# Input-gate projections moved from the attention tail to the recurrent preparation, with elementwise steps moved between VectorE, ScalarE and GpSimd

### What does this kernel compute?

```python
RWKV_COLS = (RWKV_WIDTH, RWKV_WIDTH, RWKV_WIDTH, RWKV_WIDTH, DECAY_RANK, ICL_RANK)
DSA_COLS = (DSA_WIDTH, HEAD_DIM, HEAD_DIM, IDX_HEADS * IDX_DIM, IDX_DIM, IDX_HEADS, DSA_WIDTH)
DIL_COLS = (DIL_WIDTH, DIL_WIDTH, DIL_WIDTH, DIL_WIDTH)
...
    def step(state, inp):
        r_t, w_t, k_t, v_t, kk_t, a_t = inp
        sa = jnp.einsum('bhvk,bhk->bhv', state, -kk_t)
        state = (state * w_t[:, :, None, :]
                 + sa[..., None] * (kk_t * a_t)[:, :, None, :]
                 + v_t[..., None] * k_t[:, :, None, :])
        return state, jnp.einsum('bhvk,bhk->bhv', state, r_t)
```

### Which lines change?

In the script the three `gate` entries (five chunks) and their activations `gact` move from the end of the layer into the preparation of the recurrence, ahead of `rows 2 0`; all `rows` entries follow later, and the attention part has no projections left. Recurrent steps that had been split into more `yield`s are joined (43 steps become 41). Three products of 768 elements (`g`, `bq`, `rq`) and the four operations that set up `Um` go from VectorE to GpSimd. The scaling of the eight attention probabilities (`P`) goes from ScalarE to VectorE. `FT` is placed over `H`, the score buffers get space of their own, and `rs` no longer shares space with the gates. The memory load of the sync engine is counted from the item that is now the layer's last.

```diff
-            if j.turn == "A" and "times" not in j.more:
+            if j.turn == "A":
                 for p, l in j.scales():
                     v.tensor_scalar(p, p, l, None, MUL).then_inc(*put("attn_v", ("P", j.id)))
...
-        if s == 2 and (j.turn == "V" or "times" in j.more):
+        if s == 2 and j.turn == "V":
...
+            mh = Map(0)
+            self.FT = mh(9 * S, "p (c t) -> p c t", c=9)
...
-                   cols 5, zout 4, R, cols 6, mix 4, R, rows 2 0, zout 5, mix 5, R, rows 2 1, zout 6, mix 6, R, rows 2 2, R, rows 2 3, R, R,
-                   rows 3 0, rout 2, R, rows 3 1, R, R, rows 3 2, ropei, R, rows 3 3, R, rows 0 0, rout 3, FTi, R, R, rows 0 1, R, sel 1 0,
-                   rows 0 2, R, sel 1 1, sel 0 0, rows 0 3, R, R, sel 1 2, sel 0 1, rows 1 0, rout 0, R, sel 1 3, sel 0 2,
-                   rows 1 1, R, R, sel 1 4, sel 0 3, rows 1 2, R, sel 1 5, rows 1 3, R, R, sel 0 4, rout 1, gate 0, ropeq, R,
-                   sel 1 6, sel 0 5, FT, R, sel 0 6, R"""
+                   cols 5, zout 4, R, cols 6, mix 4, R, gate 0, zout 5, mix 5, R, gate 1, zout 6, mix 6, R, gate 2, gact 0, R,
+                   rows 2 0, gact 1, R, rows 2 1, gact 2, R, rows 2 2, R, rows 2 3, R, rows 3 0, rout 2, R, rows 3 1, ropei, R, rows 3 2, R,
+                   rows 3 3, FTi, R, rows 0 0, rout 3, R, rows 0 1, sel 1 0, R, rows 0 2, sel 1 1, sel 0 0, R, rows 0 3, sel 1 2, sel 0 1, R,
+                   rows 1 0, rout 0, sel 1 3, sel 0 2, R, rows 1 1, sel 1 4, sel 0 3, R, rows 1 2, sel 1 5, R, rows 1 3, sel 0 4, R,
+                   rout 1, sel 1 6, ropeq, R, sel 0 5, FT, R, sel 0 6, R"""
...
-        lists = [both("dil", 1, 0), both("dil", 0, 1) + [[("part", 5, 3)]], both("dsa", 1, 3), both("dsa", 0, 4),
-                 [[("gate", 1)], [("gate", 2), ("gact", 0)], [("gact", 1)], [("gact", 2)]]]
+        lists = [both("dil", 1, 0), both("dil", 0, 1) + [[("part", 5, 3)]], both("dsa", 1, 3), both("dsa", 0, 4)]
...
-        v.tensor_tensor(g_, g_, m.tmp, MUL).then_inc(*put("rwkv_v", ("g", l)))
...
-        v.tensor_tensor(m.bq, m.bq, m.E2, MUL).then_inc(*put("rwkv_v", ("bq", l)))
...
-        v.tensor_tensor(m.kr[:, :, 1, :], r_, m.cs, MUL).then_inc(*put("rwkv_v", ("rq", l)))
...
+        yield
+        q.wait_ge(*got("sg g", l))
+        g_.tensor_tensor(gate, gate, m.tmp, MUL).then_inc(*put("rwkv_g", ("g", l)))
+        yield
+        for _ in range(4):
+            yield
+        q.wait_ge(*got("b", l))
+        q.wait_ge(*got("e2", l))
+        g_.tensor_tensor(m.bq, m.bq, m.E2, MUL).then_inc(*put("rwkv_g", ("bq", l)))
+        yield
+        q.wait_ge(*got("e1", l))
+        q.wait_ge(*got("z", l, 2))
+        g_.tensor_tensor(m.kr[:, :, 1, :], r_, m.cs, MUL).then_inc(*put("rwkv_g", ("rq", l)))
+        yield
+        for _ in range(7):
+            yield
+        for b in range(2):
+            us = slice(6 * b, 6 * b + 6)
+            q.wait_ge(*got("M", l, "b", b, 1))
+            q.wait_ge(*got("prep pe", l))
+            g_.tensor_tensor(m.Um[:, us, :], m.Mb[:, us, 0:64], bc(C("level0t"), 1, 6), MUL).then_inc(*put("rwkv_g"))
+            q.wait_ge(*own("rwkv_g"))
+            g_.tensor_tensor(m.Um[:, us, :], bc(I64, 1, 6), m.Um[:, us, :], SUB).then_inc(*put("rwkv_g", ("U", l, 0, b)))
...
-                if c0 == 0:
-                    q.wait_ge(*got("rope", ("L", l)))
-                else:
+                if c0:
                     q.wait_ge(*got("gd", l, c0 - 2))
```

More of the change, by code:

```diff
@@ L145, in __init__ @@
         self.index, self.width, self.items, self.offset = index, 0, [], 0
-N_R, R_LOOP_END = 43, 39
+N_R, R_PREP, R_LOOP, R_LOOP_END, R_ATTN = 41, 14, 27, 37, 39
 JOBS = {("dil", 1): (0, 1), ("dil", 0): (2, 3), ("dsa", 1): (4, 5), ("dsa", 0): (6, 7)}
@@ L837, in __init__ @@
             az = Map(self.ztat)
-            flat = lambda x: x.rearrange("p c t -> p (c t)")
-            sms, pts = [flat(self.kq), flat(self.kk)] + az.some(2, 768), m.some(2, 768) + az.some(2, 768)
-            self.FT = m(9 * S, "p (c t) -> p c t", c=9)
+            sms, pts = m.some(2, 768), m.some(2, 768)
+            sms, pts = sms + az.some(2, 768), pts + az.some(2, 768)
             gat = m.at
@@ L854, in __init__ @@
             self.Y = Map(XTat).parts(8)
-            mm_(S)
-            self.rs = self.gd[:, 4, :]
+            self.rs = mm_(S)
             self.sq = mm_.some(4, 512, "p (c t) -> p c t", c=2)
@@ L955, in rwkv_pe @@
             pe.matmul(ps[:, 0:256], BONES, m.tmp[:, j, :], start=True, stop=True).then_inc(*put("rwkv_pe", ("kk2 sum", l, j)))
-        yield
-        yield
         yield
@@ L1214, in rwkv_v @@
         yield
-        q.wait_ge(*got("sg g", l))
-        v.tensor_tensor(g_, g_, m.tmp, MUL).then_inc(*put("rwkv_v", ("g", l)))
         yield
@@ L1236, in rwkv_v @@
         v.tensor_tensor(m.kr[:, :, 0, :], m.kk, m.sg, MUL).then_inc(*put("rwkv_v", ("kkq", l)))
-        q.wait_ge(*got("b", l))
-        q.wait_ge(*got("e2", l))
-        v.tensor_tensor(m.bq, m.bq, m.E2, MUL).then_inc(*put("rwkv_v", ("bq", l)))
         yield
@@ L1250, in rwkv_v @@
                 .then_inc(*put("rwkv_v", ("rk", l)))
-        yield
         q.wait_ge(*own("rwkv_v"))
         v.tensor_tensor(m.kq, m.kq, m.E2, MUL).then_inc(*put("rwkv_v", ("kq", l)))
-        q.wait_ge(*got("e1", l))
-        v.tensor_tensor(m.kr[:, :, 1, :], r_, m.cs, MUL).then_inc(*put("rwkv_v", ("rq", l)))
         yield
@@ L1282, in rwkv_v @@
         yield
[L1283 to L1289, removed]
         yield
@@ L1380, in rwkv_g @@
         m = lm[l]
-        gate = m.zm[:, 9:12, :]
-        for _ in range(30):
+        r_, gate = m.zm[:, 0:3, :], m.zm[:, 9:12, :]
+        yield
[21 more added lines that the diff above has]
+            g_.tensor_tensor(m.Um[:, us, :], bc(I64, 1, 6), m.Um[:, us, :], SUB).then_inc(*put("rwkv_g", ("U", l, 0, b)))
+        yield
+        for _ in range(12):
             yield
@@ L1545, in layer_v @@
                 q.wait_ge(*own("proj_v"))
+                q.wait_ge(*got("gd", l, 4))
                 rope_v(v, q, ("I", l), m.zt[:, :, 1152:1536], 12, 32, 4, "r8c", "r8s", *m.SQ3)
@@ L2640, in _ @@
         eng.dma_start(lm[0].PT, dr["pT"].rearrange("p (l c t) -> p l c t", l=2, c=2)).then_inc(*land("ple", ("p",)))
-        n_mem = where[known.at_items["gate", 1, 4]][0].index + 3 if tiles else 3
+        n_mem = where[known.at_items["rows", 1, 1]][0].index + 3 if tiles else 3
         for n in range(3, len(tiles)):
```

### What does the profiler show before the change?

One profiled execution on the slowest core, in us unless ns is written; L12 is line 12 of the kernel. 1 busy time (PEld: TensorE's weight loads), 2 busy tenths in 40 slices (PEclk: granted clock), 3 DMA queues, 4 the chain that ended last, 5 costly groups with the idle time before them and its releaser, 6 DMA issues.

```text
span 1372.0 us, 24899 instructions
## 1 busy us (share of the span) xinstructions
PE 1160.4 (85%) x10397; PEld 1074.9 (78%) x10397; DVE 945.4 (69%) x1719; ACT 697.7 (51%) x1256; POOL 118.1 (9%) x126
## 2 busy tenths in 40 slices
PE   6799866888898669679967799997979869999796
PEld 6688765888787659577845799996978849999696
DVE  5687955666879646676768668886548475788752
ACT  5642256546432465545437655655434464656541
POOL 2000000110000002240000011110011001011100
PEclk9899987989999869889959999998988979999898
DMA  8332110344321005424410244544524304445450
GB/s 333 102 112 91 63 62 22 116 171 143 123 96 65 32 10 183 146 90 176 173 62 1 82 162 160 181 168 170 197 103 162 123 1 142 148 172 185 142 181 31
DMA packets 24448, 167.55 MB, mean 122 GB/s; under 512 B 2704, under 2 KB 2832, under 8 KB 8592
## 3 DMA queue, kind: packets, MB, share of 16 engines
q1 hardware_dynamic: 24336, 165.96, 34.7%
HBM read 164.90 MB, written 1.05 MB: 121 GB/s over the span
## 4 chain that ended last, share of the span: by engine, by line
PE 41%; DVE 34%; ACT 17%; issue 5%; DMA 1%; POOL 1%; POOLq 0%; DVEq 0%; SPq 0%; ACTq 0%
DVE WL L381 8%; PE ps L427 8%; PE ps L422 7%; PE ps L424 7%; DVE ARENA L2029 5%; ACT WH L368 4%; DVE FR L381 4%; PE ps L445 3%; PE ps L453 2%; PE ps L447 2%; ACT ARENA L745 2%; ACT FR L368 2%; PE ps L643 2%; DVE ARENA L2021 2%; ACT L484 1%
## 5 line engine op out<-in xcount | busy, mean ns | idle before, releaser
L381 DVE TENSOR_TENSOR WL<-raw,WH 128x1024 fp32r<-128x1024 f32 (+4 forms) x225 | 263.0, 1189 | 145.9 <-ACT WH L368 145.5
L422 PE MATMUL ps<-FR,WH 128*128 128x256 f32 x1248 | 310.9, 289 | 29.8 <-ACT WH L368 14.3
L424 PE MATMUL ps<-FR,WH 128*128 128x256 f32 x1248 | 307.0, 286 | 2.4 <-POOL FR L501 0.9
L368 ACT ACTIVATE WH<-raw 128x1024 fp32r<-128x1024 f32 (+4 forms) x225 | 217.7, 989 | 120.5 <-PE ps L427 77.4
L422 PEld LDWEIGHTS ps<-FR,WH 128*128 128x128 f32 x1248 | 244.5, 196 | 36.3 <-ACT WH L368 11.8
L424 PEld LDWEIGHTS ps<-FR,WH 128*128 128x128 f32 x1248 | 244.0, 196 | 6.0 <-POOL FR L501 2.1
L422 PE MATMUL ps<-FR,FR 128*128 128x256 f32 x680 | 170.8, 288 | 8.7 <-ACT FR L497 7.3
L427 PE MATMUL ps<-FR,WL 128*128 128x256 f32 x1248 | 172.5, 281 | 0.3 <-DVE WL L381 0.3
L424 PE MATMUL ps<-FR,FR 128*128 128x256 f32 x680 | 169.9, 287 | 0.9 <-DVE FR L501 0.7
L381 DVE TENSOR_TENSOR FR<-raw,FR 128x1024 fp32r<-128x1024 f32 (+2 forms) x100 | 117.4, 1193 | 76.3 <-ACT FR L368 76.3
L427 PEld LDWEIGHTS ps<-FR,WL 128*128 128x128 f32 x1248 | 158.6, 193 | 0.6 <-DVE WL L381 0.6
(11 more groups left out here) (308 smaller groups left out, 1790.6 us busy)
## 6 DMA issues: line engine op xcount, KB each, us to landing
raw<-wst_in SPq DMA_DIRECT2D x121, 1024.0 KB, 5.0
raw<-wst_in SPq DMA_DIRECT2D x17, 896.0 KB, 4.6
raw<-wst_in SPq DMA_DIRECT2D x11, 768.0 KB, 4.4
raw<-wst_in SPq DMA_DIRECT2D x4, 968.0 KB, 4.7
raw<-wst_in SPq DMA_DIRECT2D x2, 912.0 KB, 4.6
cst<-cst_in SPq DMA_DIRECT2D x1, 1681.0 KB, 15.4
X<-xT_in SPq DMA_DIRECT2D x2, 512.0 KB, 6.4
ARENA<-memT_in SPq DMA_DIRECT2D x1, 1024.0 KB, 4.8
```

Source lines behind the costliest of these rows:

```text
L368: a.activation(hi[:, 0:cols], src, ACT.Copy).then_inc(*put("split_hi", ("hi", i)))
L381: v.tensor_tensor(lo[:, 0:cols], src, hi[:, 0:cols].bitcast(F32), SUB).then_inc(*put("split_lo", ("lo", i)))
L422: pe.matmul(out, hv[:, k, :], src.hi[:, c, :], start=k0 == 0 and k == ks[0], stop=False)
L424: pe.matmul(out, hv[:, k, :], src.lo[:, c, :], start=False, stop=False)
```

### How long did it take before?

| what | value |
|---|---|
| median of 3 runs | 1369.4 us |
| profiled execution | 1373.83 us, span 1372.0 us |
| TensorE matmul busy | 1160.4 us (85%) |
| VectorE busy | 945.4 us (69%) |
| ScalarE busy | 697.7 us (51%) |
| GpSimd busy | 118.1 us (9%) |
| chain that ended last | PE 41%, DVE 34%, ACT 17%, issue 5% |

### What did the forecast say?

It took the tail as bound by waits between engines and the preparation by VectorE's recurrence steps and weight splits. Two layers at 7 us lost early and 10 us won in the tail gave -6 us: 1363 us, range 1347 to 1385 us.

### Faster or slower?

Run time went up by 0.86%.

The changed kernel takes 1381.95 us (median of 4 runs, 1379.48 to 1385.2) against 1370.52 us, a ratio of 1.0086 with a 95% interval of 1.0065 to 1.0107: 11.4 us slower. The forecast was 1363 us and faster.

What follows compares the result with a forecast made beforehand.

Steps and rivals of the forecast that it cites:

- The early loss: Preparation of the recurrence: three more gate chunks per layer ahead of `rows`, put at a loss of 7 us per layer.
- 3.6 us of splits: Preparation: VectorE's weight splits for three more chunks per layer, 3 x 1.19 = 3.6 us.
- 3 us of gate products: Preparation: the gate products cost VectorE some 3 us more per layer.
- 3 us of relief: Preparation: three products moved to GpSimd relieve VectorE of some 3 us.
- 2 to 3 us of waits: Preparation: VectorE waits in script order for each gate chunk, taken at 2 to 3 us.
- TensorE's 8.3 us: Preparation: TensorE's time for the three added chunks, expected to fit partly in its 6.6 us of idle time.
- The tail: End of each layer, no engine full: 5.5 + 3.8 + 2 = 11 us less, some 10 us realised.
- three table loads of 1.28 us: Tail: with the gate's sigmoids gone the exponential table stays loaded; three loads on the chain fall away, 3.8 us.
- +7 - 10 us: Per layer: 7 us lost early, 10 us won in the tail; over two layers 2 x (7 - 10) = -6 us.
- The probability scaling: Tail: scaling the attention probabilities on VectorE saves perhaps 0.5 us.
- GpSimd's products: Preparation: a 768-element product takes about 2.1 us on GpSimd, ahead of TensorE's transposes; three relieve VectorE of some 3 us.
- The way to the other side: Full projection stage gains 8.3 us plus 4 us waits; tail returns 7: 10.6 us more, 1380 us; slower overall 0.35.

### Why was the prediction wrong?

The measured outcome, 11.4 us slower (1381.95 against 1370.52 us), has two causes. The main one is the place of the gate chunks: in the preparation they pushed the `rows` projections behind the recurrence's first transposes, into a stretch in which TensorE is already full. The new script alone (the order of the entries, the joined steps and the memory layout, with the products and `Um` back on VectorE and the probability scaling back on ScalarE) made the kernel 6.1 us slower (1376.67 us, ratio 1.0050, 1.0033 to 1.0067). The second cause is the move of the probability scaling to VectorE. It cost 5.0 us on the kernel before, 5.4 us on top of the new script alone (1382.03 us), and 2.8 us in the complete change (1379.16 us without it). Adding GpSimd's part (three products and the set-up of `Um`) to the other two changed nothing that the medians show (1381.95 against 1382.03 us).

**The early loss (the step that failed).** The prediction put the early loss at 7 us per layer, because the chunks would partly fit in TensorE's 6.6 us of idle time. Its own terms come to more: 3.6 us of splits and 3 us of gate products less 3 us of relief, 2 to 3 us of waits and 2.1 us for GpSimd's product are 7.7 to 8.7 us, before any of TensorE's 8.3 us is counted. The new script alone lengthened the stretch from the recurrence's norm (the matmuls that sum the squared keys) to the rotary embedding from 95.2 to 107.5 us in layer 0, by 12.3 us, and by 11.5 us in layer 1. In the trace of the complete change it was 14.8 and 13.0 us longer. With the new script alone TensorE's busy time in this stretch of layer 0 rose by 8.8 us, about the full price of three chunks, and its idle time rose from 5.9 to 9.3 us. The chunks did not enter the idle time; they took the place of the `rows` pieces that had filled part of it. In the kernel before, the first low-part matmuls of `rows` started at 70.2 us, 9.3 us after the norm, and four of the 16 pieces ran ahead of the transposes. In the new script all 16 run behind the transposes, from 82.2 us on, where TensorE is busy for 78.59 of 79.0 us. Ahead of the transposes TensorE waits 4.3 us for a split of weights, where it had waited 4.2 us for another VectorE result before, so that wait is no part of the loss.

The order is what made this stage longer. With the same joined steps and memory layout, but `rows` first again and all chunks late, the stretch from the first transpose to the last piece of `rows` fell from 77.6 to 67.2 us. With three chunks late and the `rows` still behind the transposes it stayed at 77.8 us, while TensorE stood idle for 11.9 us ahead of it. Neither placement won the time back: these two kernels took 1377.0 and 1382.01 us. In the first the tail grew by 3.8 and 3.2 us against the kernel before, and TensorE ran at a lower granted clock there (0.77 and 0.80 against 0.83 and 0.85).

**The tail (right in size for the script, not for the whole change).** The prediction took 11 us of matmuls, table loads and small steps out of the tail and expected some 10 us of it back. With the new script alone, the tail from the rotary embedding to the layer's last group of three high parts fell from 66.4 to 56.4 us in layer 0 and from 65.6 to 57.3 us in layer 1. It counted three table loads of 1.28 us as saved; six became one. In the trace of the complete change the tail gave back only 3.6 and 7.4 us. The sum of the script alone is thus some +12 - 9 us per layer and not +7 - 10 us.

**The probability scaling (wrong sign).** The prediction saved 0.5 us with it. On the kernel before, this move alone cost 5.0 us (ratio 1.0035, 1.0017 to 1.0054). It was sized by how long an instruction takes and not by where it stands: VectorE executes it ahead of the recurrence's next state step, which began 2.5 us later in layer 0 (194.68 against 192.18 us), while ScalarE had done the scaling beside that step. The two scalings of 768 elements took 1.45 and 1.16 us there beside GpSimd's operations, against 0.62 us where GpSimd was idle. In the complete change they took 0.62 us each, and the two of 384 elements stood beside GpSimd and took 1.18 and 0.96 us against 0.42 us. How much of the cost is the place and how much the slower instruction was not measured apart, and the traces of this move alone show 1.4 and 2.3 us in the two tails, 3.7 of the 5.0 us.

**GpSimd's products (mechanism missed, small here).** The prediction counted 3 us of relief for VectorE and about 2.1 us for a product of 768 elements. The two products took 2.45 and 2.80 us, and two splits of weights beside them took 5.58 us instead of 2.35 us, so the relief was used up by VectorE's own slower instructions. In the old script this part alone cost 10.9 us (ratio 1.0081, 1.0057 to 1.0106), partly because TensorE waited and ran its next matmuls at a granted clock of 0.54. On top of the new script alone it lengthened the stretch from the norm to the last piece of `rows` by only 1.9 and 1.7 us per layer. In both scripts TensorE waits for VectorE at that place; why the old script pays more is only argued from the clock.

**The way to the other side.** The prediction named 1380 us as the strongest slower outcome: all of TensorE's 8.3 us added to the full stage, 4 us of new waits, and a tail that gives back 7 us. The mechanism of its early part is the one that the new script alone shows: 8.8 us more work and 3.5 us more idle time in layer 0. That its total is close to 1381.95 us is partly luck. With the script alone the tail gave back 8 to 10 us and not 7, and the scaling, which this case does not count as a cost, made up the rest.

What stays open: GpSimd's part shows 1.5 to 2.5 us per layer in the traces of the complete change and nothing in its median, and the intervals are too wide to tell. No run kept the chunks early with the `rows` ahead of the transposes as well, and none has the memory layout or the joined steps alone.

### What carries over to other kernels?

Idle time of an engine in a stage is not free room: ask which instructions fill it now, and what the moved work pushes behind the point where that engine is full. Here chunks that went ahead of other matmuls only changed places with them, and TensorE's busy time in the stage rose by their full price, 8.8 us. When an elementwise step changes its engine, look first at what stands behind it in program order on the new engine, and at what GpSimd runs beside it, and only then at its own duration.

### What did the runs show of the hardware?

VectorE instructions were 2 to 3 times as long while GpSimd multiplied from SBUF: 912-element splits 2.75 us against 1.10 us, three scalings of 256 elements 2.46 us against 0.80 us, a scaling of 768 elements 1.45 us against 0.62 us. GpSimd's products of 768 elements took 2.45 to 2.80 us beside them, against 1.84 us for the product `g`. In one place the two engines started almost together, with the scaling alone moved to VectorE, in layer 1: VectorE's scaling began at 474.24 us and kept its 0.62 us, and GpSimd's operation, begun at 474.31 us, took 1.40 us instead of 1.00 us. The slower one is not always VectorE. With GpSimd's part alone, after TensorE had been busy for only 2.56 of 5 us, the next 5 us were granted 0.54 of the full clock, close to its lower level of 1.2 GHz, and twelve transposes took 2.82 us instead of 1.53 us. With all chunks behind the `rows`, the same 794 matmuls from the last piece of `rows` on kept TensorE busy for 59.60 us at a mean granted clock of 0.77, against 54.80 us at 0.83 before.
